# Attention tiles without masked sample columns: sample rows first, and matmuls of 4 rows over their keys

## The chip, the cores and the metric

The kernel runs on all 8 cores of one Trainium2 chip. The cores share nothing while they run: each has its own slice of the prompt and one of the 8 sample sequences. The metric is the device time of the slowest core, in microseconds.

## What is computed

The reference is one inference step of a decoder trunk of two layers, for a prompt of 512 tokens and 8 sample sequences of 4 tokens, which share all weights. Layer 0 has sliding-window attention (12 query heads, 4 key heads, window 128, a learned sink for each head), layer 1 a gated convolution of 3 taps. Both have, in parallel, cross-attention of 4 heads into 256 memory tokens, then an output projection and a squared-ReLU MLP of 4096. Everything is float32.

```python
# token mixer of layer 0, prompt: keys of the block before and of this block
s = einsum("bnqkgd,bnskd->bnkgqs", qb, kb) * HEAD_DIM ** -0.5
pr = _sink_softmax(s, mask, sink)            # 0 <= qpos - kpos < 128
# sample: keys of the cache (128) and of the 4 new tokens
kk = concatenate([kbuf, k]); vv = concatenate([vbuf, v])
# both layers, prompt and sample with their own memory keys mk, values mv
s = einsum("bthd,bmhd->bhtm", q, mk) * HEAD_DIM ** -0.5
o_x = einsum("bhtm,bmhd->bthd", softmax(s), mv)
x = x + concatenate([o_self, o_x]) @ w_out
x = x + square(relu(rms_norm(x) @ w_up)) @ w_down
```

## The kernel before

Each core computes 64 prompt tokens of its own (`OWN`), 4 sample tokens (`ST`) and 2 prompt tokens ahead of its own (`HALO`, for the convolution): T = 70 rows, in this order. The 128 prompt tokens before them (`xhalo`) give keys and values only. Weights stream from HBM in 92 units of 1 MB (`wst`, 128 x 2048) through a ring of 9 buffers, `w_stage`; the DMA of unit n is issued by SyncE once TensorE has finished unit n - 9 (`w_used`). ScalarE rounds each unit to `w_hi` (line 690), VectorE makes the rest, `w_lo` (line 972), and TensorE adds three products for each 128 x 512 piece (lines 338 to 340), so a unit is 12 matmuls. The order of the work on each engine is written out by hand, and semaphores count it.

The part around the change is the attention:

- TensorE, layer 0, from 66 us on. The panel of memory keys and values of layer 1 (`memory(1)`, 16 steps of three matmuls) is cut up to lie between the attention's pieces. `self_score` (line 501): for each of 12 heads one matmul of 70 query rows by 326 key columns: 128 of `xhalo`, 70 of the core's own rows, 128 of the sample's cache. Heads come in pairs, one from rows 0 to 63 of `qT` and `kT` and one from rows 64 to 127. `cross_scores` (line 464): for each of 4 heads 70 x 512, 256 prompt memory tokens and 256 of the sample's. Masks (`mself`, `mx`) take away what a row must not see, so most of the work in the sample's columns is thrown away.
- VectorE, `score` (line 1078): adds the mask, scales, and takes the row's minimum, from PSUM to `p_s` or `p_x`. ScalarE, `exps` (line 753): exponential and row sum. POOL (`normalise`, line 1359) divides `p_s`; VectorE (`cross_normalise`, line 1093) divides `p_x`.
- TensorE turns the probabilities: `turn_p` (lines 507, 509, 513), three blocks of key columns for each of 3 heads; `turn_px` (line 470), four blocks of 128. ScalarE (`probs_out`) or VectorE (`cross_probs`, line 1127) copies them to `pT` and `pxT`. Then `self_values` (lines 522 to 524) and `cross_values` (line 478) add three or four products in `dn`. In layer 0 the four cross heads follow one another, turn, copy, values, and then `out_proj` starts (line 338 with `oT_hi`).
- Layer 1: `cross_scores` stands between the panels 2 and 3 of the convolution's projection; on VectorE scores, normalisations, copies and the convolution's taps (lines 1202 to 1230) lie between the `w_lo` of the units.

Of the kernel before, what the change touches and what calls it, by code (L numbers as in the profile page):

```python
# [19 lines left out]
D = 1024  # L20
# [3 lines left out]
HALO = 2  # L24
# [21 lines left out]
KEYS = H + T + WINDOW  # L46
SROW = KEYS + 2
XKEYS = 2 * NMEM
CONV_IN = 3 * CH + NXH * HD
# [21 lines left out]
B_MX = B_MSELF + KEYS  # L71
B_N = B_MX + XKEYS
# [13 lines left out]
def build_kernel(nc, xm, xh, mem, wst, ca, cb, kcT, vc, xkT, xv, o_y, o_kv, o_kc, o_vc, o_m, o_cv):  # L86
# [18 lines left out]
    p_x, _ = place("p_x", [128, NXH, XKEYS], at=at_mem)  # L105
# [5 lines left out]
    p_s, _ = place("p_s", [128, NQH, SROW])  # L111
# [19 lines left out]
    tT, _ = place("tT", [128, CC, T1 + 2])  # L131
# [5 lines left out]
    kT, _ = place("kT", [128, 2, KEYS])  # L137
# [5 lines left out]
    pT, _ = place("pT", [128, 2, 3, GRP * T])  # L143
# [33 lines left out]
    with ExitStack() as ctx:  # L177
# [19 lines left out]
        pt_a, pt_b, pt_x, pt_x_last, pv = (sem(n) for n in ("pt_a", "pt_b", "pt_x", "pt_x_last", "pv"))  # L197
# [50 lines left out]
        N_X = (NQH, NQH + NXH)  # L248
        E_X = (2, 4)

        def px_out(l, h):

            return (pt_x_last, h - 1) if l and h >= 2 else (pt_x, NXH * l + h + 1)

        def px_parts(l, h):
            return tp_bank((f"px{l}", h))[:, 0:4 * T].rearrange("p (c t) -> p c t", c=4)

        def conv_parts(i):
# [3 lines left out]
            return ((dst[:, :, HALO:HALO + OWN], src[:, :, 0:OWN], None), (dst[:, :, OWN + 2 * HALO:T + 2], src[:, :, OWN:T1], None),  # L262
# [8 lines left out]
        def _(sp):  # L271
# [19 lines left out]
            sp.dma_start(kT[:, :, H + T:KEYS], kcT).then_inc(ld["kc"], 16)  # L291
# [1215 lines left out]
```

## Time and profile before

| | |
|---|---|
| median of 3 runs | 353.55 us (353.54 to 353.87) |
| the profiled execution | 354.08 us, its slowest core's span 352.1 us (cores 348.2 to 352.1) |
| busy, TensorE | 321.8 us, 91% |
| busy, VectorE | 276.1 us, 78% |
| busy, ScalarE | 251.5 us, 71% |
| busy, POOL | 46.3 us, 13% |
| HBM | 100.32 MB read, 0.82 MB written, 287 GB/s over the span |

The span runs from the first to the last instruction of a core; the execution's own time has a little around it. Busy is time in which an engine executes; a matmul's end is modelled, so a busy TensorE is not one at its peak. A timeline row holds the start, the duration, engine and line, output and inputs by their names, shapes, how many instructions it merges, and in brackets how long the engine stood idle before and who released it. In a row of TensorE the stationary operand is given as rows*columns, the moving one as rows x columns; a float32 matmul is two instructions, a transpose one. PEld is the loading of weights, which overlaps.

### The profile page before, as it was taken

What the parts mean: (1) busy time and instruction counts of PE and PEld (TensorE: products, weight loads), DVE (VectorE), ACT (ScalarE), POOL (GpSimd) and SP (SyncE); (2) the same over time, 40 slices, a digit from 0 to 9 for tenths busy, and PEclk for the clock granted to TensorE, in tenths of its full rate; (3) what the DMA queues carried; (4) which work ended last, traced back from release to release, by engine and by line L of the source; (5) the groups of instructions that cost most, each with busy time, mean ns of one, the idle gap of its engine ahead of it and who ended that gap; (6) DMA issues with size and microseconds to landing.
All of it is one profiled execution on the core that took longest, in us unless ns stands there. A gap on an engine that the chain in (4) does not pass through costs nothing.

```text
span 352.1 us, 4048 instructions; the slowest of 8 cores (348.2 to 352.1 us)
## 1 busy us (share of the span) xinstructions
PE 321.8 (91%) x1526; PEld 198.1 (56%) x1526; DVE 276.1 (78%) x277; ACT 251.5 (71%) x285; POOL 46.3 (13%) x48
## 2 busy tenths in 40 slices
PE   1799687999998999999999989987989999999995
PEld 1465376647764666666666545554546666566662
DVE  3368796389578997977798789998888877977782
ACT  3497864787656987797778778877588877797760
POOL 0052394444100930000000000000000000000000
PEclk9999968999999999999999999999999999999999
DMA  6999999830359999999999999999999999999800
GB/s 180 308 330 341 310 354 341 294 130 0 119 191 297 333 287 333 328 330 335 351 339 346 351 343 340 343 326 316 333 316 309 332 343 341 330 347 348 293 2 32
DMA packets 15930, 101.39 MB, mean 288 GB/s; under 512 B 1798, under 2 KB 2822, under 8 KB 4136
## 3 DMA queue, kind: packets, MB, share of 16 engines
q1 hardware_dynamic: 15672, 100.60, 85.4%
q0 software_dynamic: 240, 0.54, 0.4%
q8 instruction: 12, 0.20, 0.2%
q14 instruction: 6, 0.05, 0.1%
HBM read 100.32 MB, written 0.82 MB: 287 GB/s over the span
## 4 chain that ended last, share of the span: by engine, by line
PE 64%; DVE 16%; DMA 8%; POOL 4%; SPq 3%; ACT 2%; issue 1%; ACTq 0%
PE acc L338 12%; PE acc L340 11%; PE acc L339 11%; DVE w_lo L972 9%; PE dn L338 8%; DMA w_stage<-wst 8%; PE dn L339 8%; PE dn L340 8%; POOL s L1313 1%; SPq L276 1%; PE tp L598 1%; POOL s L1315 1%; ACT w_hi L690 1%; DVE x L1145 1%; PE tp L501 1%
## 5 line engine op out<-in xcount | busy, mean ns | idle before, releaser
L972 DVE TENSOR_TENSOR w_lo<-w_stage,w_hi 128x2048 fp32r<-128x2048 f32 x87 | 196.7, 2299 | 27.5 <-ACT w_hi L690 27.5
L690 ACT ACTIVATE w_hi<-w_stage 128x2048 fp32r<-128x2048 f32 (+1 forms) x91 | 165.6, 1851 | 15.3 <-PE acc L340 8.4
L338 PE MATMUL acc<-w_hi,xT_hi 128*70 128x512 f32 (+1 forms) x192 | 77.9, 406 | 6.1 <-DVE w_lo L972 3.1
L340 PE MATMUL acc<-w_lo,xT_hi 128*70 128x512 f32 (+1 forms) x192 | 76.3, 397 | 0.0
L339 PE MATMUL acc<-w_hi,xT_lo 128*70 128x512 f32 (+1 forms) x192 | 76.3, 397 | 0.0
L338 PE MATMUL dn<-w_hi,uT_hi 128*70 128x512 f32 (+1 forms) x128 | 50.6, 395 | 0.0
L339 PE MATMUL dn<-w_hi,uT_lo 128*70 128x512 f32 (+1 forms) x128 | 50.3, 393 | 0.0
L340 PE MATMUL dn<-w_lo,uT_hi 128*70 128x512 f32 (+1 forms) x128 | 50.3, 393 | 0.0
L338 PEld LDWEIGHTS acc<-w_hi,xT_hi 128*70 128x70 f32 (+1 forms) x192 | 27.1, 141 | 25.8 <-issue 6.1
L340 PEld LDWEIGHTS acc<-w_lo,xT_hi 128*70 128x70 f32 (+1 forms) x192 | 27.0, 141 | 18.2 <-issue 0.6
L339 PEld LDWEIGHTS acc<-w_hi,xT_lo 128*70 128x70 f32 (+1 forms) x192 | 27.1, 141 | 14.8 <-issue 0.2
L690 ACT ACTIVATE uT_hi<-tp 128x280 fp32r<-128x280 f32 (+1 forms) x16 | 6.5, 403 | 32.3 <-PE tp L598 32.3
L340 PEld LDWEIGHTS dn<-w_lo,uT_hi 128*70 128x70 f32 (+1 forms) x128 | 17.8, 139 | 12.0
L339 PEld LDWEIGHTS dn<-w_hi,uT_lo 128*70 128x70 f32 (+1 forms) x128 | 17.7, 139 | 11.5
L338 PEld LDWEIGHTS dn<-w_hi,uT_hi 128*70 128x70 f32 (+1 forms) x128 | 17.7, 139 | 11.5
L338 PE MATMUL acc<-w_hi,mT_hi 128*128 128x512 f32 x32 | 16.0, 498 | 3.3 <-DVE w_lo L976 3.3
L976 DVE SCALAR_TENSOR_TENSOR w_lo<-w_stage,con_a,w_hi 128x512 fp32r<-128x512 f32 x16 | 14.1, 946 | 1.7 <-ACT w_hi L690 1.7
L1383 POOL DMA_DIRECT2D o_cv<-z x1 | 0.6, 606 | 107.7 <-DVE z L1216 107.7
L339 PE MATMUL acc<-w_hi,mT_lo 128*128 128x512 f32 x32 | 14.3, 448 | 0.0
L340 PE MATMUL acc<-w_lo,mT_hi 128*128 128x512 f32 x32 | 14.1, 440 | 0.0
L338 PE MATMUL acc<-w_hi,oT_hi 128*70 128x512 f32 (+1 forms) x32 | 12.8, 400 | 1.2 <-DVE oT_lo L1120 1.2
L339 PE MATMUL acc<-w_hi,oT_lo 128*70 128x512 f32 (+1 forms) x32 | 12.6, 393 | 0.0
(150 smaller groups left out, 356.1 us busy)
## 6 DMA issues: line engine op xcount, KB each, us to landing
w_stage<-wst SPq DMA_DIRECT2D x91, 1024.0 KB, 12.9
w_stage<-wst SPq DMA_DIRECT2D x4, 256.0 KB, 6.7
memx<-mem SPq DMA_DIRECT2D x1, 1024.0 KB, 16.3
xhalo<-xh SPq DMA_DIRECT2D x1, 512.0 KB, 9.1
mkT<-xkT SPq DMA_DIRECT2D x2, 256.0 KB, 20.7
xvs<-xv SPq DMA_DIRECT2D x1, 512.0 KB, 16.3
con_b<-cb SPq DMA_DIRECT2D x1, 342.0 KB, 12.8
x<-xm SPq DMA_DIRECT2D x1, 280.0 KB
```

The costliest lines, as they stand in the source:

```text
L276: sp.dma_start(w_stage[:, n % NSTG, :], wst[n]).then_inc(w_in[n % NSTG], 16)
L338: pe.matmul(out, a_hi, w_hi[:, sh, w], start=(first and j == 0), stop=False)
L339: pe.matmul(out, a_lo, w_hi[:, sh, w], start=False, stop=False)
L340: mm = pe.matmul(out, a_hi, w_lo[:, sl, w], start=False, stop=(last and j == KU - 1))
L501: pe.matmul(bank[0:T, 0:KEYS], qT[r, kv // 2 * GRP + g, :], kT[r, kv // 2, :], start=True, stop=True).then_inc(tp_full, 1)
L598: mm = pe.transpose(bank[:, c * rows:(c + 1) * rows], u_act[0:rows, g % 2, c * 128:(c + 1) * 128], ident[0:rows, 0:rows])
L690: return act.activation(out, in_, ACT.Copy, **kw)
L972: ins = dve.tensor_tensor(w_lo[:, n % NSTG, :], w_stage[:, n % NSTG, :], w_hi[:, n % NHI, :].bitcast(f32), ALU.subtract)
L976: ins = dve.scalar_tensor_tensor(w_lo[:, n % NSTG, w], w_stage[:, n % NSTG, w], gains[j], w_hi[:, n % NHI, w].bitcast(f32), ALU.mult, ALU. ...
L1145: dve.tensor_tensor(xs, src[0:rows, :], xs, ALU.add).then_inc(x_add, 1)
L1313: pool.tensor_tensor(t1, k, tab[0:rows, ti, 0, :].unsqueeze(1).broadcast_to([rows, NKV, HD]), ALU.mult)
L1315: ins = pool.tensor_tensor(t2[:, :, 32 * i:32 * i + 32], k[:, :, 32 * (1 - i):32 * (1 - i) + 32], tab[0:rows, ti, 1, 32 * i:32 * i + 32].u ...
```

## The change

The rows now stand as sample (4), own (64), halo (2). This is what the change says in numbers:

- A self score tile has KEYS = 198 columns: 128 of `xhalo` and 70 own. After its matmul (70 x 198) a second one, with the 4 sample query rows as stationary operand, writes the scores against the sample's 128 cache keys over the first 128 columns of rows 0 to 3. A cross score tile holds two heads (`hf`: heads `hf` and `hf` + 2, on one half of the rows) with 256 columns each; for each head a matmul of 70 x 256 and one of 4 x 256 over it.
- The mask of the cross scores is gone. The minimum comes from one reduction of both heads' columns, and ScalarE's exponential reads PSUM; the scale moves into the query gain (two small operations on POOL). The self mask has 198 columns.
- `turn_p` has two blocks instead of three; `turn_px` turns two heads of two blocks each, so there are two turns and two copies a layer instead of four.
- Values: prompt and sample rows have matmuls of their own (66 columns, 4 columns). `cross_values` writes beside the self values, in columns of `dn` from `XC` on.
- The rest follows the order of rows: slices in `conv_parts`, `gate`, `oc`, the outputs (`o_cv` goes out in two DMAs), and `tT`, which nothing used, is gone.

```diff
-KEYS = H + T + WINDOW
+KEYS = H + T
+KALL = KEYS + WINDOW
+XC = GRP * T
...
-                for h in heads:
-                    r = slice(64 * (h % 2), 64 * (h % 2) + 64)
-                    bank = tp_take((f"sx{l}", h), (s_max, N_X[l] + h + 1))
-                    pe.matmul(bank[0:T, :], qxT[r, h // 2, :], mkT[r, l, h // 2, :], start=True, stop=True).then_inc(tp_full, 1)
+                for hf in heads:
+                    r = slice(64 * hf, 64 * hf + 64)
+                    bank = tp_take((f"sx{l}", hf), (s_exp, E_X[l] + hf + 1))
+                    for c in range(2):
+                        out = bank[0:T, c * NMEM:(c + 1) * NMEM]
+                        pe.matmul(out, qxT[r, c, :], mkT[r, l, c, 0:NMEM], start=True, stop=True)
+                        mm = pe.matmul(out[0:ST, :], qxT[r, c, 0:ST], mkT[r, l, c, NMEM:XKEYS], start=True, stop=True)
+                    mm.then_inc(tp_full, 1)
...
+            def cross_values(l, hf):
+                pe.wait_ge(*px_out(l, hf))
+                for c in range(2):
+                    h = 2 * c + hf
+                    out = dn[l][64 * hf:64 * hf + 64, XC + c * T:XC + (c + 1) * T]
+                    for t in range(2):
+                        pe.matmul(out[:, ST:T], zm[:, l, t, 256 + h * HD:256 + (h + 1) * HD], pxT[:, hf, 2 * c + t, ST:T], start=(t == 0), stop=(t == 1))
+                    for t in range(2):
+                        mm = pe.matmul(out[:, 0:ST], xvs[:, l, t, h * HD:(h + 1) * HD], pxT[:, hf, 2 * c + t, 0:ST], start=(t == 0), stop=(t == 1))
+                mm.then_inc(pv, 1)
...
-                pe.matmul(bank[0:T, 0:KEYS], qT[r, kv // 2 * GRP + g, :], kT[r, kv // 2, :], start=True, stop=True).then_inc(tp_full, 1)
+                q = qT[r, kv // 2 * GRP + g, :]
+                pe.matmul(bank[0:T, 0:KEYS], q, kT[r, kv // 2, 0:KEYS], start=True, stop=True)
+                pe.matmul(bank[0:ST, 0:WINDOW], q[:, 0:ST], kT[r, kv // 2, KEYS:KALL], start=True, stop=True).then_inc(tp_full, 1)
...
-                pe.matmul(out, z[:, 1792:2048][:, d], pT[:, kv % 2, 0, :], start=True, stop=False)
-                pe.matmul(out, z[0:T, 1280:1536][:, d], pT[0:T, kv % 2, 1, :], start=False, stop=False)
-                pe.matmul(out, vcs[:, d], pT[:, kv % 2, 2, :], start=False, stop=True).then_inc(pv, 1)
+                old, new, out = (ap.rearrange("p (g t) -> p g t", g=GRP) for ap in (pT[:, kv % 2, 0, :], pT[0:T, kv % 2, 1, :], out))
+                for t, v in ((slice(ST, T), z[:, 1792:2048]), (slice(0, ST), vcs)):
+                    pe.matmul(out[:, :, t], v[:, d], old[:, :, t], start=True, stop=False)
+                    mm = pe.matmul(out[:, :, t], z[0:T, 1280:1536][:, d], new[:, :, t], start=False, stop=True)
+                mm.then_inc(pv, 1)
...
+            def cross_exps(l, hf):
+
+                act.wait_ge(s_max, N_X[l] + hf + 1)
+                for c in range(2):
+                    i = 2 * hf + c
+                    ins = act.activation(p_x[0:T, i, :], tp_bank((f"sx{l}", hf))[0:T, c * NMEM:(c + 1) * NMEM], ACT.Exp,
+                                         bias=smx[0:T, 0, NQH + i:NQH + i + 1], scale=-1.0, accum_out=smx[0:T, 1, NQH + i:NQH + i + 1])
+                ins.then_inc(s_exp, 1)
...
-            mself, mx = con_b[0:T, B_MSELF:B_MSELF + KEYS], con_b[0:T, B_MX:B_MX + XKEYS]
-            def cross_scores(l, p):
-                for h in range(2 * p, 2 * p + 2):
-                    score((f"sx{l}", h), p_x[0:T, h, :], mx, XKEYS, 3.0e38, NQH + h)
+            def cross_scores(l, hf):
+
+                tp_wait(dve, (f"sx{l}", hf))
+                src = tp_bank((f"sx{l}", hf))[0:T, :].rearrange("p (h k) -> p h k", h=2)
+                dve.tensor_reduce(smx[0:T, 0, NQH + 2 * hf:NQH + 2 * hf + 2], src, AX.X, ALU.min).then_inc(s_max, 1)
...
+                g = con_b[0:T, B_HG + HG_QX[l] * HD:B_HG + (HG_QX[l] + 1) * HD]
+                ins = pool.tensor_scalar(g, g, -SCALE, None, ALU.mult)
```

How the order of instructions changes, at three places. The shape at the end of such a row is that of the output: rows x columns.

TensorE, the first pair of self scores in layer 0, with the matmuls of the memory panel around it, before:

```order
L340 MATMUL acc<-w_lo,mT_hi 128x512
L501 MATMUL tp<-kT,qT 70x326 x2
L338 MATMUL acc<-w_hi,mT_hi 128x512
L339 MATMUL acc<-w_hi,mT_lo 128x512
L340 MATMUL acc<-w_lo,mT_hi 128x512
```

and now:

```order
L344 MATMUL acc<-w_lo,mT_hi 128x512
L515 MATMUL tp<-kT,qT 70x198
L516 MATMUL tp<-kT,qT 4x128
L515 MATMUL tp<-kT,qT 70x198
L516 MATMUL tp<-kT,qT 4x128
L342 MATMUL acc<-w_hi,mT_hi 128x512
```

Each head has two matmuls, a wide and a narrow one, and the narrow one of the first head stands before the wide one of the second. The other five pairs have the same form.

TensorE, the first cross scores of layer 0, with a step of the panel and `turn_p(0)` behind them, before:

```order
L464 MATMUL tp<-mkT,qxT 70x512 x2
L338 MATMUL acc<-w_hi,mT_hi 128x512
L339 MATMUL acc<-w_hi,mT_lo 128x512
L340 MATMUL acc<-w_lo,mT_hi 128x512
L507 MATMUL tp<-con_a,p_s 128x70 x3
L509 MATMUL tp<-con_a,p_s 70x70 x3
L513 MATMUL tp<-con_a,p_s 128x70 x3
L464 MATMUL tp<-mkT,qxT 70x512 x2
```

and now:

```order
L470 MATMUL tp<-mkT,qxT 70x256
L471 MATMUL tp<-mkT,qxT 4x256
L470 MATMUL tp<-mkT,qxT 70x256
L471 MATMUL tp<-mkT,qxT 4x256
L342 MATMUL acc<-w_hi,mT_hi 128x512
L343 MATMUL acc<-w_hi,mT_lo 128x512
L344 MATMUL acc<-w_lo,mT_hi 128x512
L522 MATMUL tp<-con_a,p_s 128x70 x3
L524 MATMUL tp<-con_a,p_s 70x70 x3
L470 MATMUL tp<-mkT,qxT 70x256
```

The two matmuls that stood together were on different halves of the rows; the four that stand together now are all on one half, and `turn_p` has one block less.

VectorE, layer 1, from the first cross scores to the taps, before:

```order
L1078 ISA p_x,soft_stats<-tp,con_b 70x512
L1216 TENSOR_TENSOR z<-z 70x256
L972 TENSOR_TENSOR w_lo<-w_stage,w_hi 128x2048
L1083 RECIPROCAL soft_stats<-soft_stats 70x2
...
L1202 TENSOR_SCALAR vT<-tp,con_b 128x2x2
L1093 TENSOR_TENSOR p_x<-p_x,soft_stats 70x1024
L972 TENSOR_TENSOR w_lo<-w_stage,w_hi 128x2048
L1083 RECIPROCAL soft_stats<-soft_stats 70x2
L1127 COPY pxT<-tp 128x280
L1093 TENSOR_TENSOR p_x<-p_x,soft_stats 70x1024
L1127 COPY pxT<-tp 128x280
```

and now:

```order
L1107 TENSOR_REDUCE soft_stats<-tp 70x2
L1224 TENSOR_TENSOR z<-z 70x256
L979 TENSOR_TENSOR w_lo<-w_stage,w_hi 128x2048
L1090 RECIPROCAL soft_stats<-soft_stats 70x2
L1107 TENSOR_REDUCE soft_stats<-tp 70x2
...
L1210 TENSOR_SCALAR vT<-tp,con_b 128x2x2
L1100 TENSOR_TENSOR p_x<-p_x,soft_stats 70x512
L979 TENSOR_TENSOR w_lo<-w_stage,w_hi 128x2048
L1090 RECIPROCAL soft_stats<-soft_stats 70x2
L1136 COPY pxT<-tp 128x280
L1100 TENSOR_TENSOR p_x<-p_x,soft_stats 70x512
```

Two reductions stand where four scores were (they come two by two), the normalisations have half the columns, and the second copy is gone.

## Rows read from the trace of the kernel before

**Rows 1.** The page: the chain that ended last, by engine.
```profile
PE 64%; DVE 16%; DMA 8%; POOL 4%; SPq 3%; ACT 2%; issue 1%; ACTq 0%
```

**Rows 2.** Windows by stage, core 1; the columns stand in the first line.
```profile
core 1: us, PE busy (x) PEld busy (x) DVE busy (x) ACT busy (x) POOL busy (x), PEclk, DMA share, GB/s
115.00:200.00 85.00, 84.60 (x391) 51.54 (x390) 72.00 (x39) 66.96 (x54) 11.21 (x8) 1.00 0.99 332
220.00:240.00 20.00, 18.45 (x115) 11.11 (x114) 19.48 (x38) 14.50 (x23) 0.61 (x1) 1.00 1.01 334
40.00:60.00 20.00, 14.84 (x50) 11.03 (x49) 18.37 (x23) 12.49 (x23) 15.30 (x12) 0.77 1.02 340
66.00:96.00 30.00, 29.32 (x183) 17.84 (x182) 22.39 (x51) 23.66 (x56) 11.09 (x11) 1.00 0.30 106
```

**Rows 3.** Timeline of ScalarE, end of layer 0's MLP.
```profile
197.02 1.92 ACT L690 ACTIVATE w_hi<-w_stage 128x2048 fp32r<-128x2048 f32 x1 [0.60 <-DMA w_stage<-wst]
```

**Rows 4.** Timeline of TensorE, self scores: two pairs of heads, and heads alone.
```profile
66.28 0.77 PE L501 MATMUL tp<-kT,qT 64*70 64x326 f32 x4
...
66.98 0.50 PE L338 MATMUL acc<-w_hi,mT_hi 128*128 128x512 f32 x1
...
67.89 0.77 PE L501 MATMUL tp<-kT,qT 64*70 64x326 f32 x4
...
73.07 0.76 PE L501 MATMUL tp<-kT,qT 64*70 64x326 f32 x2
74.51 0.49 PE L501 MATMUL tp<-kT,qT 64*70 64x326 f32 x1 [0.68 <-DVE soft_stats L1078]
```

**Rows 5.** Timeline of TensorE, the values of the first key head.
```profile
81.69 0.57 PE L522 MATMUL dn<-pT,z 128*64 128x210 f32 x2
...
82.09 0.52 PE L523 MATMUL dn<-pT,z 70*64 70x210 f32 x2
...
82.45 0.52 PE L524 MATMUL dn<-pT,vcs 128*64 128x210 f32 x2
82.90 0.50 PE L338 MATMUL acc<-w_hi,mT_hi 128*128 128x512 f32 x1
```

**Rows 6.** Timeline of TensorE, four transposes between panel matmuls.
```profile
90.96 0.40 PE L340 MATMUL acc<-w_lo,mT_hi 128*128 128x512 f32 x1
91.19 0.41 PE L470 MATMUL tp<-con_a,p_x 70*128 70x70 f32 x4
91.41 0.47 PE L338 MATMUL acc<-w_hi,mT_hi 128*128 128x512 f32 x1
```

**Rows 7.** Groups by shape, 60 to 97 us: busy us, mean ns.
```profile
L1359 POOL TENSOR_TENSOR p_s<-p_s,soft_stats 70x978 f32<-70x978 f32 x4 | 7.2, 1816 | 5.1 <-DVE soft_stats L1083 5.1
```

**Rows 8.** Timeline of TensorE, around the second cross scores.
```profile
77.01 0.50 PE L338 MATMUL acc<-w_hi,mT_hi 128*128 128x512 f32 x1
...
78.47 1.08 PE L464 MATMUL tp<-mkT,qxT 64*70 64x512 f32 x4
79.48 0.50 PE L338 MATMUL acc<-w_hi,mT_hi 128*128 128x512 f32 x1
```

**Rows 9.** Timeline of TensorE, start and end of layer 0's cross tail.
```profile
92.18 0.41 PE L470 MATMUL tp<-con_a,p_x 70*128 70x70 f32 x4
...
95.83 0.45 PE L338 MATMUL acc<-w_hi,oT_hi 128*70 128x512 f32 x1
```

**Rows 10.** Timeline of VectorE, layer 1: score, `w_lo`, normalisation, copy.
```profile
222.56 0.69 DVE L1078 CUSTOM_DVE_ANT_0 p_x<-tp,con_b 70x512 f32<-70x512 f32 x1
...
224.13 2.28 DVE L972 TENSOR_TENSOR w_lo<-w_stage,w_hi 128x2048 fp32r<-128x2048 f32 x1
...
228.02 1.21 DVE L1093 TENSOR_TENSOR p_x<-p_x,soft_stats 70x1024 f32<-70x1024 f32 x1
...
231.43 0.42 DVE L1127 COPY pxT<-tp 128x280 f32<-128x280 f32 x1
```

**Rows 11.** Timeline of TensorE, layer 1: cross scores, and a later wait.
```profile
221.45 1.94 PE L464 MATMUL tp<-mkT,qxT 64*70 64x512 f32 x8
...
231.58 0.42 PE L338 MATMUL acc<-w_hi,xT_hi 128*70 128x512 f32 x1 [1.52 <-DVE w_lo L972]
```

More of the change, by code:

```diff
@@ L473, in cross_values @@
-            def cross_values(l, h):
-                pe.wait_ge(*px_out(l, h))
-                r, c = slice(64 * (h % 2), 64 * (h % 2) + 64), h // 2
-                for t in range(4):
-                    v = zm[:, l, t, 256 + h * HD:256 + (h + 1) * HD] if t < 2 else xvs[:, l, t - 2, h * HD:(h + 1) * HD]
-                    mm = pe.matmul(dn[l][r, c * T:(c + 1) * T], v, pxT[:, h % 2, t, :], start=(t == 0), stop=(t == 3))
+                for hf in heads:
[6 more added lines that the diff above has]
+                    mm.then_inc(tp_full, 1)
@@ L564, in _ @@
             pe.wait_ge(ld["xv"], 16)
-            for h in range(NXH):
-                if h + 1 < NXH:
-                    turn_px(0, h + 1)
-                if h == 0:
-                    pe.wait_ge(o_lo, 1)
-                cross_values(0, h)
+            turn_px(0, 1)
+            cross_values(0, 0)
+            cross_values(0, 1)
             def out_proj(l, rows):
@@ L664, in _ @@
             panel(("conv", 2), U_CONV + 4, T, between=queries)
-            cross_scores(1, range(NXH))
+            cross_scores(1, (0, 1))
             panel(("conv", 3), U_CONV + 6, T, between=lambda: turn_v(1))
@@ L670, in values @@
                 pe.wait_ge(x_add, 4)
-                for h in range(2):
-                    cross_values(1, h)
-                    turn_px(1, h + 2)
+                cross_values(1, 0)
+                turn_px(1, 1)
             def last_turns():
@@ L936, in _ @@
             split_hi(U_OUT[1], U_OUT[1] + 1)
-            for h in range(2, NXH):
-                tp_wait(act, ("px1", h))
-                act.wait_ge(pv, NKV + NXH + h - 1)
-                copy(pxT[:, h % 2, :, :], px_parts(1, h)).then_inc(pt_x_last, 1)
+            tp_wait(act, ("px1", 1))
+            act.wait_ge(pv, NKV + 2)
+            copy(pxT[:, 1, :, :], px_parts(1, 1)).then_inc(pt_x_last, 1)
             tp_wait(act, ("v", 2))
@@ L1135, in _ @@
             self_lo(1)
-            for h in range(1, NXH):
-                cross_probs(0, h)
-            attn_lo(oT_lo[:, 6:8, :], dn[0][:, 0:2 * T].rearrange("p (c t) -> p c t", c=2), oT_hi[:, 6:8, :], 3)
+            cross_probs(0, 1)
+            attn_lo(oT_lo[:, 6:8, :], cross_out(0, T), oT_hi[:, 6:8, :], 3)
             split_lo(12)
@@ L1295, in _ @@
                                              hgain(g, rows)[:, 32 * (1 - hf):32 * (1 - hf) + 32], ALU.mult)
+            for l in range(2):
+                g = con_b[0:T, B_HG + HG_QX[l] * HD:B_HG + (HG_QX[l] + 1) * HD]
+                ins = pool.tensor_scalar(g, g, -SCALE, None, ALU.mult)
             ins.then_inc(tabs, 1)
@@ L1382, in _ @@
             pool.wait_ge(v_done, 3)
-            pool.dma_start(o_cv, z[OWN - 2:T1, 0:1536].rearrange("p (i two c) -> p i two c", two=2, c=256)[:, :, 1, :]).then_inc(out_a, 16)
-            pool.wait_ge(out_a, 16 * 4)
+            for i, r in enumerate((T1 - 2, ST - 2)):
+                pool.dma_start(o_cv[2 * i:2 * i + 2], z[r:r + 2, 0:1536].rearrange("p (i two c) -> p i two c", two=2, c=256)[:, :, 1, :]).then_inc(out_a, 16)
+            pool.wait_ge(out_a, 16 * 5)
 def kernel(**inputs):
@@ L1456 @@
             cb[:, B_HG + i * HD:B_HG + (i + 1) * HD] = g[None, :]
-        main = np.concatenate([own, smp, halo])
+        main = np.concatenate([smp, own, halo])
         cb[0:T, B_ROPE:B_ROPE + 2 * HD] = rope(main)
```

150 lines of the change are left out of this document (70 added, 80 removed).

## The prediction

> **What bounds the kernel now.** I read the cores first: core 1 is the slowest by some 1.6 us, and the two dies run alike, so nothing is disturbed. The chain of work that ended last is TensorE for 64% and VectorE for 16%, with 8% of transfers [rows 1]. The windows by stage show where that holds. From 66 to 96 us (attention of layer 0) TensorE is busy for 29.32 of 30 us and the DMA share is 0.30, so there the next weights wait for TensorE and not the other way round. From 115 us on the share is 0.99 to 1.01 [rows 2], and at 197 us ScalarE still waits 0.60 us for a weight unit [rows 3]: the transfers only just keep up. But each is issued when TensorE frees a buffer, so what layer 0's attention gains or loses moves both and is not absorbed. In the convolution layer (220 to 240 us) VectorE is busy for 19.48 of 20 us [rows 2], and TensorE waits 1.52 us for its `w_lo` [rows 11].
>
> **Self scores (layer 0).** A float32 matmul is two instructions. Two of 210 columns take 0.36 us [rows 5], 0.85 ns a column and instruction, so 198, 128, 256 and 326 columns cost 0.17, 0.11, 0.22 and 0.28 us each. Two heads, four instructions of 326 columns, take 0.70 us from 66.28 to 66.98; their rows last 0.77 us, and those of one head alone, two instructions, 0.76 [rows 4]. So two heads on different halves of the rows run at once. The 0.70 is 2 x 0.28 plus about 0.15 that the array pays around them. Rows 5 split it: `L524` x2 (stationary 128*64) stream for 0.36 us and the next matmul (128*128) starts after 0.45, 0.09 later; and the first two of a group take 0.40 where the later take 0.36, a weight load that nothing hides. Four transposes (70*128) between matmuls of 128*128 take 0.22 us, with nothing around them [rows 6]. [...] The built program gives the new matmuls of 4 rows a tile of 64x32, where their neighbours have 64x128. [...]
>
> I take it that each change between these two costs 0.10 us, as in rows 5, and that no second head overlaps a first one across it. A head is then 0.05 (load) + 0.34 + 0.10 + 0.22 + 0.10 = 0.80 us, a pair 1.60 instead of 0.70. The bounds are 0.70 (nothing is emptied) and 1.60; I take the upper, because rows 5 and 6 are the nearest thing to it. From 66.28 us on: 12 heads x 0.80, four steps of the memory panel at 0.91 (66.98 to 67.89 [rows 4]) and the turn of the memory keys, 0.40 (four transposes of 128 columns by rows 6), 13.65 us. So the cross scores start at 79.9.
>
> VectorE's `w_lo`, for which heads 9 to 11 wait now (0.68 us at 74.51 [rows 4]), is covered then. The score reads on VectorE, the exponentials on ScalarE and POOL's normalisation (1.8 us each for 978 columns [rows 7], about 1.1 for 594) get shorter. All three are ahead of TensorE by then: I cost them at nothing. If TensorE did not slow down, they would be worth that 0.68 us and little more.
>
> **Cross scores (layer 0).** Now two pairs of heads, 1.01 us each with both row halves at work (78.47 to 79.48 [rows 8]). After: a tile holds two heads of one row half, each 256 columns and then 4 rows of 256: 2 x (0.05 + 0.44 + 0.10 + 0.44 + 0.10) = 2.2 us, twice, with other work between. The first ends at 82.1, where the next step starts at 77.01 now: +5.1 us. The second adds 1.2: +6.3.
>
> **Turns and values (layer 0).** `turn_p` loses 3 of 9 transposes at 0.055 to 0.06 us [rows 6]: 4 x -0.18 = -0.7. Values: 6 instructions of 210 columns, 1.21 us from 81.69 to 82.90 [rows 5], become 4 of 198 (0.68), 4 of 12 columns and the 0.15 around them. One of 12 columns can hardly be quicker than its 64-column load, 0.05; bounds 0.01 and 0.06. Together 1.02: 4 x -0.19 = -0.75. The tail, 92.18 to 95.83 us [rows 9], is turn, copy by VectorE, values, four times in ping-pong. After: one turn (0.23) and two value groups of 16 short instructions at 0.054, with both copies done in time, and 0.25 around them: 2.2 us instead of 3.65, -1.45. The output projection starts at 95.83 + 6.3 - 0.7 - 0.75 - 1.45 = 99.2 us. **Layer 0: +3.3 us**, rounded down for the wait it covers.
>
> **Layer 1.** VectorE saves two scores (0.69 us each, 0.6 net of what neighbours overlap; four of 512 columns become two reductions of 512, which I price as the scores; bounds 0.45 and 0.85), 0.6 in each of two normalisations of 1.21, and one copy of 0.42, 0.35 net: 2.8 us [rows 10]. Against that, the first reduction waits for 2.2 us of matmuls instead of 1.1 and starts 1.3 us later, at 223.9; the two tiles need 4.4 us of TensorE instead of 1.9 [rows 11]. Followed through: reduction, gate and `w_lo` (2.2) end at 227.0, 0.7 later than now; TensorE's next unit (twelve matmuls of 0.23 [rows 6]) ends at 228.8, so the turn of v and VectorE's copy of it come at 229.1, 1.3 us late; the next `w_lo` ends at 232.3 (231.4 now); then a normalisation at half width and a missing copy give back 0.9. Near 239.5 both lines meet: **layer 1: +0.2 us**, its gain eaten by slower scores.
>
> **Elsewhere, at nothing.** The masks lose 640 of 838 columns, 0.18 MB; at 340 GB/s [rows 2] that is at most 0.5 us of gain, and the chain runs through POOL where it would fall. POOL's two added scalings stand before 20 us, where it waits; `o_cv` in two pieces ends long before the last wait. The MLPs are untouched: the order of the rows costs nothing.
>
> **Sum.** 354.08 + 3.3 + 0.2 = 357.6 us for the profiled execution. That one lies 0.53 above the median, 353.55, so I forecast a median of **357.0 us**. Its own range, from the bounds (some 40 changes of tile at 0.07 to 0.12 each, the 16 short value instructions, the reduction), is 355.0 to 359.0.
>
> **Rivals.**
> - *The array isn't emptied, both row halves stay full (it ends faster).* [...] Then a pair stays at 0.70 and a cross tile costs 1.9 us; the cross scores start at 75.1 (two waits shorter) and the projection at 93.3: -2.5. In layer 1 the second tile starts when the first is nearly issued, TensorE needs 2.7 us for both, and VectorE keeps 1.6 of its 2.8. Time 353.55 - 4.1 = 349.5 us. Against it: rows 5. It decides if a change costs under about 0.03 us. Chance 0.10.
> - *The changes cost, but each row half empties by itself.* Pairs 0.80, cross tiles 2.2: layer 0 -1.6, layer 1 -1.0: 350.9 us. No row shows the halves apart at a change; chance 0.06.
> - *The clock falls.* From 40 to 60 us TensorE has waits and a mean clock of 0.77; from 66 to 96 us it has 1.00 [rows 2]. With the array half empty in the scores it may fall there too: a stretch at half speed costs 2 to 4 us more: 360 us. Chance 0.08.
>
> **How the numbers follow.** A measurement of this kernel tells about 0.2%, 0.7 us, from no change. Forecast 0.76, of which 0.05 lies within 0.7 us of 353.55, since my gains on values, turns and tail may be too small a sum; the rivals 0.10, 0.06 and 0.08. Faster 0.16, same 0.05, slower 0.79. The range takes in the third rival and reaches down to the second: 350.5 to 360.5. The likeliest's own range, 355.0 to 359.0, stands beside it.
>
> **What would show it.** On TensorE a pair of self scores takes 1.6 us, in four separate groups, with the 4-row matmuls about 0.1 us away from their neighbours; a cross tile takes 2.2 us; the first projection matmul starts near 99 us; values take 1.0 us a group. In layer 1 TensorE spends 4.4 us on cross scores, VectorE stands idle about 1 us before its copy of v, and the stage's last `w_lo` is where it was. A pair at 0.7 to 0.8 us, or a projection before 95.8 us, makes the prediction wrong; a clock below 1.00 between 66 and 96 us would be the third rival.

## The result, and the profile after

The changed kernel takes **371.74 us** (median of 4 runs, 370.10 to 372.55), against 353.71 for the kernel before beside it: a ratio of 1.0483, 95% interval 1.0437 to 1.0529, some 17 to 18 us slower. The prediction said slower, 357.0 us, and its range ended at 360.5. Its direction holds, its size does not.

The page of the changed kernel (the profiled run took 371.64 us; core 6 is its slowest): the span, TensorE's busy time, the granted clock in 40 slices, and the chain by engine, which answers to [rows 1].

```profile
span 369.4 us, 4062 instructions; the slowest of 8 cores (353.2 to 369.4 us)
...
PE 340.9 (92%) x1546; PEld 207.5 (56%) x1546; DVE 268.1 (73%) x262; ACT 248.1 (67%) x280; POOL 44.8 (12%) x51
...
PEclk9999998975557999999999999999999999999999
...
PE 69%; DVE 13%; DMA 7%; POOL 4%; ACT 2%; SPq 2%; issue 1%; ACTq 0%
```

TensorE's part of the chain has grown from 64 to 69%, and the row of the clock has a hole of about four slices of 9 us, from within layer 0's attention to the output projection behind it. The cores of the same run, span and mean clock:

```profile
core 0: 360.0 us, clock 0.969
core 1: 359.5 us, clock 0.974
core 2: 369.0 us, clock 0.943
core 3: 361.4 us, clock 0.962
core 4: 353.2 us, clock 0.990
core 5: 359.4 us, clock 0.969
core 6: 369.4 us, clock 0.943
core 7: 367.1 us, clock 0.952
```

All eight run the same instructions, and yet they lie 16 us apart. So one reads two cores beside each other. Windows of core 4, then of core 6 (columns as in [rows 2]):

```profile
76.00:96.00 20.00, 20.00 (x136) 12.84 (x136) 10.15 (x19) 12.36 (x31) 5.08 (x5) 1.00 0.17 57
96.00:116.00 20.00, 18.55 (x94) 11.05 (x93) 15.74 (x16) 13.35 (x14) 0.82 (x2) 1.00 0.79 274
```

```profile
76.00:96.00 20.00, 20.00 (x69) 10.58 (x67) 8.25 (x13) 7.04 (x21) 3.91 (x4) 0.55 0.10 41
96.00:116.00 20.00, 20.00 (x89) 14.57 (x89) 6.26 (x7) 6.59 (x10) 1.04 (x1) 0.51 0.16 52
```

TensorE is busy for all of 76 to 96 us on both, but core 6 issues 69 matmuls there and core 4 136. Core 6's clock has two levels there: 1.00 from 76 to 78 us, 0.50 from 79 to 115, 1.00 from 116 on. So a mean of 0.55 over 20 us is 2 x 0.45 x 20 = 18 us at half clock, and 0.51 is another 19.6: 37.6 us in all. Every core's time at half clock between 76 and 116 us, worked out in the same way:

| core | 4 | 1 | 0 | 5 | 3 | 7 | 2 | 6 |
|---|---|---|---|---|---|---|---|---|
| us at half clock | 0 | 10.4 | 13.6 | 17.2 | 20.4 | 30.8 | 37.6 | 37.6 |
| span, us | 353.2 | 359.5 | 360.0 | 359.4 | 361.4 | 367.1 | 369.0 | 369.4 |

From 66 to 76 us all eight have 1.00, and so had all eight of the kernel before from 66 to 116 us. The spans follow the time at the lower clock: from core 4 to core 6, (369.4 - 353.2) / 37.6 = 0.43 us lost for each us of it. Spans differ by some us from other causes as well (348.2 to 352.1 in the kernel before). Measured in the stage alone, from the first self score to the first cross score of layer 1, core 4 takes 158.29 us and core 6 175.10: 16.81 / 37.6 = 0.45, and each of the other six cores that fall comes to 0.45 in the same way. The kernel's time is that of its slowest core, and all four executions have at least one core with a span of 368 to 370 us and a mean clock near 0.94, though not the same one: cores 2 and 6, then 3, then 3, then 4 and 7. (On some chips used below whole dies have a low clock later on: in `onehalf` cores 0 to 3 have 0.81 to 0.82 from 116 to 200 us and cores 4 to 7 1.00, and in the kernel before beside it the mean clocks are 0.86 to 0.88 and 0.98 to 1.00, so times there are read against the kernel before beside them, and the clock from 76 to 96 us is the measure.)

Core 4, whose clock held, shows what the change costs by itself. Its TensorE timeline: a pair of self scores and what follows it, the last score with the first cross tile and what follows, one group of values, and the end of the cross tail.

```profile
64.13 0.55 PE L515 MATMUL tp<-kT,qT 64*70 64x198 f32 x2
64.61 0.38 PE L516 MATMUL tp<-kT,qT 64*4 64x128 f32 x2
64.92 0.55 PE L515 MATMUL tp<-kT,qT 64*70 64x198 f32 x2
65.40 0.38 PE L516 MATMUL tp<-kT,qT 64*4 64x128 f32 x2
...
77.26 0.38 PE L516 MATMUL tp<-kT,qT 64*4 64x128 f32 x2
77.57 0.65 PE L470 MATMUL tp<-mkT,qxT 64*70 64x256 f32 x2
78.15 0.59 PE L471 MATMUL tp<-mkT,qxT 64*4 64x256 f32 x2
78.67 0.65 PE L470 MATMUL tp<-mkT,qxT 64*70 64x256 f32 x2
...
79.77 0.50 PE L342 MATMUL acc<-w_hi,mT_hi 128*128 128x512 f32 x1
...
91.70 0.55 PE L534 MATMUL dn<-pT,z 128*64 128x198 f32 x2
...
92.70 0.50 PE L342 MATMUL acc<-w_hi,mT_hi 128*128 128x512 f32 x1
...
94.50 0.41 PE L480 MATMUL tp<-con_a,p_x 70*128 70x70 f32 x4
...
96.62 0.45 PE L342 MATMUL acc<-w_hi,oT_hi 128*70 128x512 f32 x1
```

Where two heads stood in one group of four instructions [rows 4], there are now four groups of two. A head takes 64.92 - 64.13 = 0.79 us, a head of a cross tile 78.67 - 77.57 = 1.10 and the whole tile 79.77 - 77.57 = 2.20, a group of values 1.00, the tail from its second turn on 2.12. The rows show the stationary operand, 64*70 or 64*4, and not the tile of an instruction in the array. That stands in the program of the run: `after` as built gives a tile of 64x128 to its 20 wide score matmuls and of 64x32 to its 20 narrow ones. Core 4 of the kernel before, to compare with: first self score, start of the projection, first cross score of layer 1, and on VectorE the last pair of `w_lo`.

```profile
63.88 0.77 PE L501 MATMUL tp<-kT,qT 64*70 64x326 f32 x4
...
93.42 0.45 PE L338 MATMUL acc<-w_hi,oT_hi 128*70 128x512 f32 x1
...
219.00 1.94 PE L464 MATMUL tp<-mkT,qxT 64*70 64x512 f32 x8
...
232.54 4.49 DVE L972 TENSOR_TENSOR w_lo<-w_stage,w_hi 128x2048 fp32r<-128x2048 f32 x2
```

And VectorE of core 4 in layer 1 with the change, to set beside [rows 10] (`L1107` is the reduction, `L979` a `w_lo`, `L1210` the copy of v):

```profile
224.72 0.69 DVE L1107 TENSOR_REDUCE soft_stats<-tp 70x2 f32<-70x512 f32 x1 [1.31 <-PE tp L471]
...
229.97 0.36 DVE L1210 COPY vT<-tp 128x128 f32<-128x128 f32 x2 [1.37 <-PE tp L653]
...
235.93 4.49 DVE L979 TENSOR_TENSOR w_lo<-w_stage,w_hi 128x2048 fp32r<-128x2048 f32 x2
```

VectorE, which had no such wait there, now waits 1.31 us for cross scores and 1.37 for the turn of v. From the first cross score (222.42) to the last pair of `w_lo` are 13.51 us; on the same core before they were 13.54 (219.00 to 232.54).

### The profile page after: what moved, and what is told of

It reads as the page before. It is cut to its first block, busy times and chain, and to the rows that moved or that the text cites. A ratio compares the mean times of both kernels' runs of the same rounds, so it can differ in the third digit from the quotient of the medians.

```text
span 369.4 us, 4062 instructions; the slowest of 8 cores (353.2 to 369.4 us)
## 1 busy us (share of the span) xinstructions
PE 340.9 (92%) x1546; PEld 207.5 (56%) x1546; DVE 268.1 (73%) x262; ACT 248.1 (67%) x280; POOL 44.8 (12%) x51
## 4 chain that ended last, share of the span: by engine, by line
PE 69%; DVE 13%; DMA 7%; POOL 4%; ACT 2%; SPq 2%; issue 1%; ACTq 0%
PE acc L342 13%; PE acc L344 12%; PE acc L343 12%; DVE w_lo L979 8%; PE dn L342 7%; PE dn L343 7%; PE dn L344 7%; DMA w_stage<-wst 7%; PE tp L470 2%; PE tp L515 2%; PE tp L471 1%; POOL s L1324 1%; PE tp L606 1%; PE dn L534 1%; ACT w_hi L695 1%; POOL s L1326 1%
## 5 line engine op out<-in xcount | busy, mean ns | idle before, releaser
L979 DVE TENSOR_TENSOR w_lo<-w_stage,w_hi 128x2048 fp32r<-128x2048 f32 x87 | 197.0, 2303 | 25.6 <-ACT w_hi L695 25.6
L695 ACT ACTIVATE w_hi<-w_stage 128x2048 fp32r<-128x2048 f32 (+1 forms) x91 | 165.6, 1851 | 15.2 <-PE acc L344 10.4
L342 PE MATMUL acc<-w_hi,mT_hi 128*128 128x512 f32 x32 | 17.2, 537 | 2.7 <-DVE w_lo L983 2.7
L344 PE MATMUL acc<-w_lo,mT_hi 128*128 128x512 f32 x32 | 15.0, 468 | 0.0
L342 PE MATMUL acc<-w_hi,oT_hi 128*70 128x512 f32 (+1 forms) x32 | 13.8, 430 | 1.1 <-DVE oT_lo L1129 1.1
L343 PE MATMUL acc<-w_hi,oT_lo 128*70 128x512 f32 (+1 forms) x32 | 13.5, 421 | 0.0
```

Source lines behind the costliest of these rows:

```text
L342: pe.matmul(out, a_hi, w_hi[:, sh, w], start=(first and j == 0), stop=False)
L343: pe.matmul(out, a_lo, w_hi[:, sh, w], start=False, stop=False)
L344: mm = pe.matmul(out, a_hi, w_lo[:, sl, w], start=False, stop=(last and j == KU - 1))
L695: return act.activation(out, in_, ACT.Copy, **kw)
L979: ins = dve.tensor_tensor(w_lo[:, n % NSTG, :], w_stage[:, n % NSTG, :], w_hi[:, n % NHI, :].bitcast(f32), ALU.subtract)
```

## Experiments

The stretch to explain is the one from 76 us on. Two things distinguish the new scores from the old: the tile changes four times for a pair of heads while only one half of the rows is at work (the second head starts 0.79 us after the first), and the added matmuls have a stationary operand of 64*4, where the wide ones have 64*70 and the panel's 128*128. (A change of tile is counted here where TensorE goes into the 64x32 tile or out of it; in the rows, between 64*70 and 64*4, or from 64*4 to the panel. That such a change empties the array, as the expectations have it, is the theory's word: the runs show times and clocks. The step from the scores to the panel's 128x128 is in every kernel. The expectations of `cross4` and `selfpair` speak of 48, 24 and 16 changes; counted in this way it is 24, 12 and 8 in layer 0.) The first is the theory (**theory A** in the later expectations); rivals are the few columns, one row half alone, the mere length of the stage, and at the end the number of changes alone. Beside the times, the kernels are compared by one row, the clock from 76 to 96 us, core by core. A kernel marked *partly computed* leaves out the attention named with it.

**No change of tile (partly computed: all prompt attention is lost).**

```diff
-pe.matmul(bank[0:ST, 0:WINDOW], q[:, 0:ST], kT[r, kv // 2, KEYS:KALL], ...)
+pe.matmul(bank[0:T, 0:WINDOW], q[:, 0:T], kT[r, kv // 2, KEYS:KALL], ...)
-mm = pe.matmul(out[0:ST, :], qxT[r, c, 0:ST], mkT[r, l, c, NMEM:XKEYS], ...)
+mm = pe.matmul(out[0:T, :], qxT[r, c, 0:T], mkT[r, l, c, NMEM:XKEYS], ...)
```

> The changed kernel, but its narrow score matmuls (self and cross, both layers) have all 70 rows as stationary operand instead of the 4 sample rows; they write over the prompt rows' scores too, so the prompt's attention is not computed. Same number of instructions and same columns streamed; no change of tile. Theory A (each change between tiles 64x128 and 64x32 empties the array for 0.10 us and keeps the two row halves apart; the lower clock follows from that stretch of the kernel): a pair of self scores 0.70 to 0.80 us, granted clock 1.00 from 60 to 96 us on all cores, time 349 to 350.5 us. Rival B (the clock falls for another part of the change, the short values, the fewer masked columns or the single row half of the cross tiles): pairs as in A, but the clock stays at half in attention on some cores and the time is 360 us or more.

Measured: 350.68 us, ratio 0.9877 (0.9838 to 0.9916) to the kernel before; clock 1.00 from 76 to 96 us on all eight cores, spans 344.9 to 348.6. With the same number of score instructions and more rows in them, the kernel stands at 0.9877 of the kernel before where the change stands at 1.0483, some 21 us quicker. Everything else in the change (values, turns, fewer columns for VectorE and POOL) is together a gain.

**32 rows instead of 4 (partly computed: the attention of prompt rows 4 to 31 is lost).** The same diff with 32 for `T`; the stationary operand of the narrow matmuls is 64*32, and in this run's program as built their tile is still 64x32.

> The changed kernel, but the narrow score matmuls have 32 rows instead of 4 (they overwrite 28 prompt rows' scores, so part of the prompt's attention is not computed). The tile is 64x32 as with 4 rows, so every change of tile stays. Theory A1 (it is the emptied array and the halves kept apart that lower the clock): pairs 1.6 us, clock as low as in the changed kernel, 368 to 372 us. Theory A2 (it is that only 4 columns of the array work): pairs 1.6 us but a clock of 1.00, 356 to 358 us.

Measured: 374.07 us (363.18 to 375.55); all eight cores fall, to 0.62 to 0.74 from 76 to 96 us. The execution with 363.18 us is the one in which no core has a mean clock below 0.969, so none of the long falls. A stationary operand of 32 columns instead of 4 does not keep the clock up: that there are only 4 is not the cause.

**4 rows in the self scores alone (partly computed: the prompt's cross-attention is lost).** Only the second pair of lines of the first diff.

> The changed kernel with 4-row matmuls in the self scores alone; the narrow cross matmuls of both layers have 70 rows and overwrite the prompt's cross scores, so the prompt's cross-attention is not computed. Theory A: pairs 1.6 us, and the cross tiles 1.9 us each in layer 0; at full clock 355 to 356 us. If the clock is lowered by the self scores it falls between 66 and 80 us as in the changed kernel and the time is 362 us or more; if by the cross scores, it stays at 1.00.

Measured: 370.90 us, ratio 1.0459 (1.0389 to 1.0528). Three of eight cores fall (cores 2, 3 and 6); the slowest, core 6:

```profile
76.00:96.00 20.00, 20.00 (x69) 12.89 (x69) 8.25 (x14) 6.89 (x20) 3.27 (x3) 0.53 0.07 31
```

So the twelve self heads are enough for a fall (two of the three last 34 us), though on fewer cores here than in the change.

**The same work with the pairs put side by side** (complete work: self and cross).

```diff
-for each head: wide; 4 rows
+for bank, q, k in parts:
+    pe.matmul(bank[0:T, 0:KEYS], q, k[:, 0:KEYS], start=True, stop=True)
+for bank, q, k in parts:
+    pe.matmul(bank[0:ST, 0:WINDOW], q[:, 0:ST], k[:, KEYS:KALL], ...)
...
+for rows, keys in ((T, slice(0, NMEM)), (ST, slice(NMEM, XKEYS))):
+    for c in range(2):
+        for hf in range(2):
+            pe.matmul(banks[hf][0:rows, ...], qxT[r, c, 0:rows], mkT[r, l, c, keys], ...)
```

(The first line stands for the loop of the change. Both cross tiles of layer 0 are taken together, before the first turn.)

> The changed kernel, its work complete, with the two heads of a pair side by side: both wide matmuls, then both narrow ones; and the two cross tiles likewise, four wide, then four narrow. Two changes of tile a pair instead of four, and both row halves at work in each. Theory A: a pair takes 0.05 + 0.34 + 0.10 + 0.22 + 0.10 = 0.8 us instead of 1.6, all cross scores of a layer 2.0 instead of 4.4; if the clock holds, 350 to 351 us, faster than the kernel before; if the narrow matmuls alone lower it, pairs of 0.8 us at full clock, but cores with half clock after 77 us, and 355 us or more. Rival (the halves are not kept apart by the order, a narrow matmul just costs): pairs stay near 1.6 us and the time above 365 us.

> paired once more (complete work: self and cross scores both as wide, wide, ..., 4 rows, 4 rows, ...). Theory: clock 1.00 in attention on all cores, 0.985 to 0.992 of the kernel before; about 350.6 us on a quiet chip. Rival (its first interval was luck of the chip): within 0.2% of the kernel before.

Measured: 350.62 us, ratio 0.9879 (0.9837 to 0.9920), and on another chip 353.19 against 356.72, ratio 0.9896 (0.9859 to 0.9933). It computes all that the change does, in another order, and is quicker than both kernels. TensorE's timeline of core 1, second time:

```profile
65.79 0.56 PE L517 MATMUL tp<-kT,qT 64*70 64x198 f32 x4
66.28 0.38 PE L519 MATMUL tp<-kT,qT 64*4 64x128 f32 x4
66.59 0.50 PE L342 MATMUL acc<-w_hi,mT_hi 128*128 128x512 f32 x1
...
74.00 0.56 PE L517 MATMUL tp<-kT,qT 64*70 64x198 f32 x4 [0.97 <-DVE soft_stats L1086]
...
75.88 2.05 PE L470 MATMUL tp<-mkT,qxT 64*70 64x256 f32 x16 [0.21 <-DVE soft_stats L1086]
...
92.48 0.45 PE L342 MATMUL acc<-w_hi,oT_hi 128*70 128x512 f32 x1
...
220.45 2.05 PE L470 MATMUL tp<-mkT,qxT 64*70 64x256 f32 x16
```

and its window:

```profile
76.00:96.00 20.00, 19.95 (x151) 14.55 (x151) 12.85 (x20) 13.31 (x31) 7.89 (x5) 1.00 0.21 78
```

Groups of four again: both row halves run at once, and a pair with two changes of tile takes 66.59 - 65.79 = 0.80 us instead of 1.58. TensorE now waits 0.97 us for VectorE's score, as it did before [rows 4]. From the first self score to the projection are 26.69 us; before, on core 1, 29.55 (66.28 to 95.83 [rows 4, 9]). On this core most of it is lost again: from the projection to the first cross score of layer 1 are 127.97 us (92.48 to 220.45), where before they were 125.62 (95.83 to 221.45 [rows 9, 11]). In the MLP of layer 0 ScalarE waits for weight units seven times here, 6.7 us in all, where before the waits were 1.0 us. The order of the scores is not what does it: in `paired`, the same program on another chip, the core waits 0.4 us in all and takes 125.80 us over the same way, so there the gain arrives almost whole. The longest wait of `paired_b`:

```profile
197.20 1.91 ACT L696 ACTIVATE w_hi<-w_stage 128x2048 fp32r<-128x2048 f32 x1 [1.36 <-DMA w_stage<-wst]
```

**Only the self scores side by side, one row half without changes, and the cross scores alone.** The first kernel is complete work. The second is partly computed (prompt attention and the scores of key heads 1 and 3 are lost), the third too (the prompt's self attention is lost).

```diff
 selfpair: the first hunk of the diff above alone
 onehalf: 70 rows as in the first experiment, and
-r = slice(64 * (kv % 2), 64 * (kv % 2) + 64)
+r = slice(0, 64)
 cross4: 70 rows in the self scores alone
```

> As rows70 (the 4-row score matmuls have 70 rows, so there is no change of tile in the scores and the prompt's attention is not computed), and the self scores of both heads of a pair are taken from rows 0 to 63 of the array, so two heads can no longer run at once and the second key head's scores are not computed. Theory A (the clock falls where the array is emptied by changes of tile AND works with one row half alone): no change of tile, so no half clock in attention; a pair takes about 1.15 us instead of 0.70, six pairs cost 2.7 us, time about 353.4 us (352 to 355). Rival B (one row half alone, without any emptying, is enough for the clock to fall): half clock for 10 us or more in attention on several cores, time above 359 us. Rival C (the falls are a matter of how long the stage of scores lasts, as much as of its kind): some cores with up to 10 us at half clock, 354 to 358 us.

> The counterpart of self4: the self scores' narrow matmuls have 70 rows (no change of tile there; the prompt's self attention is not computed), the cross scores keep the 4-row matmuls of the change. Theory A with self4's result (twelve self heads, 48 changes of tile between 64 and 80 us, suffice for the fall): the two cross tiles of layer 0 are only 16 changes of tile in two pieces of 2.2 us with panel matmuls between, and should not bring it down: clock 1.00 in attention, time rows70's 350.7 plus about 1 to 2.5 us for changes of tile in both layers, 352 to 353.5 us. Rival (any stretch of two microseconds with changes of tile brings the clock down): half clock for 10 us or more in attention on some cores, 358 us or more, and possibly a fall in layer 1 at 222 us as well.

> Complete work: the change with only the self scores reordered (wide, wide, 4 rows, 4 rows), cross scores as in the change. Theory A: 24 changes of tile instead of 48 in the self scores, the heads of a pair side by side, so no fall of the clock there, as in paired; the cross scores cost what they do in cross4. About 1 to 2.5 us above paired's 350.6: 351.5 to 353.5 us, clock 1.00 in attention. Rival (the cross tiles alone bring the clock down): 358 us or more.

Measured beside 375.91 us for the kernel before: 375.80, 375.67 and 378.10 us. The kernel before itself takes 22 us more here, so these times tell little; the clock is 1.00 from 76 to 96 us on all eight cores of all three. But nothing shows that the change itself falls on this chip, so they were run again beside it.

> The changed kernel once more, unchanged, as a control beside the three that follow on the same chip. Theory A: half clock for 10 us or more in attention on most cores, wherever it runs, 368 to 374 us. If this chip shows no fall for it on cores that run undisturbed, then the absence of a fall in the kernels beside it says nothing of their instructions.

> The same kernel as onehalf, beside a control this time (narrow score matmuls of 70 rows, so no change of tile and no prompt attention; both heads of a pair from rows 0 to 63, so the second key head's scores are not computed). Theory A: no half clock in attention where the control has it, 353 to 354 us. Rival B (one row half alone is enough): half clock in attention as in the control, 359 us or more.

> The same kernel as cross4, beside a control (70 rows in the narrow self scores, the prompt's self attention not computed; cross scores as in the change). Theory A: no half clock in attention, 352 to 354 us. Rival: half clock as in the control, 358 us or more.

> The same kernel as selfpair, beside a control (complete work; self scores reordered as wide, wide, 4 rows, 4 rows, cross scores as in the change). Theory A: no half clock in attention, 351.5 to 354 us. Rival: half clock as in the control, 358 us or more.

Measured, beside 364.63 us for the kernel before: the change 379.84, `onehalf_b` 363.12, `cross4_b` 363.98, `selfpair_b` 364.93. All four lie above their expected times, as the kernel before lies above its 353.7 us. The windows of core 2 of the change, and then of core 2 of `onehalf_b`:

```profile
76.00:96.00 20.00, 20.00 (x65) 11.09 (x64) 7.95 (x12) 6.34 (x18) 2.61 (x3) 0.52 0.04 15
```

```profile
76.00:96.00 20.00, 20.00 (x144) 14.73 (x143) 10.40 (x15) 12.28 (x26) 4.12 (x4) 1.00 0.21 80
```

The change falls on all eight cores (0.52 to 0.74 from 76 to 96 us), the three others on none of 24. (The expectation of `after_c` below puts the start of the falls within the self scores, from 61 us on. In the profile's own time the clock is 1.00 from 66 to 76 us on every core that falls. By windows of 1 us, the falls of the change, its repetitions, `rows32` and `self4` begin between 76 and 83 us: 14 to 16 us behind the first self score, and 1 to 3 behind the last.) A row half alone, with TensorE busy throughout and no change of tile, holds the clock; so do the 4-row cross scores of layer 0 without the self ones, and the change with only its self scores reordered. The cross scores of layer 1, eight changes in 4.4 us, bring no fall either: in the first profile of the change all eight cores have 1.00 from 200 to 300 us.

**Number of changes, or row halves kept apart?** `split4` (complete work) cuts each self score in two by keys: four changes a pair, both halves filled. `pairhalf` (partly computed: the scores of key heads 1 and 3 are lost) keeps two changes a pair with one half alone.

```diff
 split4, on the paired self scores (shortened):
+for c in range(2):
+    w, n = slice(c * KEYS // 2, (c + 1) * KEYS // 2), slice(c * WINDOW // 2, (c + 1) * WINDOW // 2)
     for bank, q, k in parts: wide, keys w
     for bank, q, k in parts: 4 rows, keys KEYS + n
 pairhalf, on the paired self scores:
-r = slice(64 * (kv % 2), 64 * (kv % 2) + 64)
+r = slice(0, 64)
```

> Control: the changed kernel once more beside the next two. Every theory: half clock for 10 us or more beginning within the self scores (from 61 us on) on most of the eight cores, 368 us or more.

> Complete work: selfpair with every score matmul cut in two by key columns, 99 and 99, 64 and 64, so that a pair has four changes of tile as in the change, but both row halves are filled at each step (wide, wide, 4 rows, 4 rows, wide, wide, 4 rows, 4 rows); the fixed cost of two changes and two exposed loads comes on top, about 0.2 to 0.3 us a pair, 1.2 to 1.8 us in all. Theory N (the number of changes of tile in a short stretch brings the clock down): half clock beginning in the self scores on several cores, as in after_c. Theory H (the row halves kept apart, with changes of tile, bring it down): no fall beginning there, about 1.5 us above selfpair, 353 to 355 us on a quiet chip.

> selfpair with both heads of a pair taken from rows 0 to 63 of the array (the second key head's scores are not computed): two changes of tile a pair and one row half at work throughout, as long a stage of scores as in the change less some 0.2 us a pair. Theory N: no fall of the clock beginning in the self scores, 355 to 357 us on a quiet chip. Theory H: half clock beginning there on several cores, as in after_c. If neither this nor split4 falls, both together are needed.

Measured beside 360.40 us: the change 377.16, ratio 1.0332 (1.0173 to 1.0490), seven of eight cores fall; `split4` 363.63, ratio 1.0097 (1.0057 to 1.0137), one core falls; `pairhalf` 364.82, ratio 1.0110 (1.0050 to 1.0169), none. The core of `split4` that falls, core 5:

```profile
76.00:96.00 20.00, 20.00 (x97) 10.51 (x94) 9.38 (x19) 8.13 (x27) 4.62 (x4) 0.66 0.13 49
```

So neither theory holds alone. Halves apart without the many changes did not do it on 16 cores (`onehalf_b`, `pairhalf`); four changes a pair with full halves did it on one of 8; both together on 22 of 24 in three runs of the change. All kernels by this row:

| kernel | changes of tile a self pair | row halves | us a pair | cores below 1.00, 76 to 96 us |
|---|---|---|---|---|
| the change, three times | 4 | apart | 1.58 | 7, 8, 7 of 8 |
| 32 rows | 4 | apart | 1.6 | 8 of 8 |
| self alone | 4 | apart | 1.58 | 3 of 8 |
| `split4` | 4 | together | 1.06 | 1 of 8 |
| `pairhalf` | 2 | apart | 1.34 | 0 of 8 |
| paired, selfpair, five times | 2 | together | 0.80 | 0 of 40 |
| `onehalf`, twice | 0 | apart | 1.26 | 0 of 16 |
| cross alone (`cross4`), twice | 0 (4 a cross tile) | apart in cross | 0.70 | 0 of 16 |
| before, 70 rows | 0 | together | 0.70 | 0 of 16 |

**What is the order of the cross scores worth?**

> selfpair once more beside paired (only the self scores reordered; the cross scores as in the change, tile by tile with four changes each). Theory: no fall in attention; slower than paired by what the halves kept apart cost in four cross tiles of 2.2 instead of 1.0 to 1.2 us, 1 to 2.5 us: 351.5 to 353 us on a quiet chip, 0.993 to 0.999 of the kernel before. Rival: the cross order is hidden (VectorE or the transfers cover it), same as paired within 0.5 us.

Measured beside `paired_b` on one chip: 356.14 against 356.72, ratio 0.9983 (0.9963 to 1.0004), where `paired_b` has 0.9896. With the self scores alone put right, the change is worth nothing that can be told; the cross order is worth 0.87%, 3.1 us. By the two intervals that can be about 1.6 to 4.6 us, so it is not told apart from the 1 to 2.5 expected; the rival, that it is hidden, is refuted. Of these, 2.15 us lie in layer 0 (first self score to projection on core 1: 28.84 against 26.69 us).

## Why the prediction was wrong

- **What bounds the kernel** was right: in attention TensorE does (busy for 20 of 20 us), and what it loses there is carried on (core 4: the projection 3.20 us late, layer 1's first cross score 3.42). What it gains is carried on too in `paired` (2.83 us in attention on core 1, 2.65 left at layer 1), less so on the chip of `paired_b`.
- **Self scores.** A change of tile was priced at 0.10 us, halves kept apart: a head 0.80, measured 0.79; a pair 1.60, measured 1.58. From the first score to the cross scores: forecast 13.62 us (66.28 to 79.9), measured 13.44 on core 4. The rivals in which the array is not emptied (0.70 a pair), or each half by itself (0.80), are refuted on this step. That the array is emptied was the author's reading of [rows 5] and [rows 6]; no run shows what it does at a change, only that a pair takes 0.71 us in `rows70` without one, 0.80 in `paired_b` with two, and 1.58 with four and the halves apart.
- **Cross scores** 2.2 us a tile, measured 2 x 1.10. **Values** 1.02 us a group, measured 1.00. **Tail** 2.2, measured 2.12. Together: first self score to projection 32.9 us forecast (66.28 to 99.2), 32.49 measured. Layer 0 was to lose 3.3 us; on core 4 it loses 2.95 (32.49 against 29.54 before, 63.88 to 93.42).
- **Layer 1** was to lose 0.2 us; it gains 0.03. The wait before the copy of v, about 1 us forecast, is 1.37. The first reduction was to start 1.3 us later; from the first cross score it starts 2.30 us on instead of 1.12, so 1.18 later. The four cross heads take 4.4 us as forecast.
- **The sum at full clock** was therefore right in size: +3.5 forecast, and core 4's span is +3.1 (353.2 against 350.1). That is one core, and cores at full clock differ by some us (348.2 to 352.1 in the kernel before); the stages above carry the reading more than this span does.
- **The step that failed** is the clock. The sum has it at nothing, and the only place where it is priced is the third rival: "With the array half empty in the scores it may fall there too: a stretch at half speed costs 2 to 4 us more: 360 us. Chance 0.08." Its place was nearly right (the falls begin at or just behind the first cross tile, not in the self scores). Its ground was not enough: with one row half alone and no change of tile, `onehalf` holds 1.00 on 16 cores of 16. Its price was far too low, and a chance of 0.08 is little for what came in every execution. At 0.43 us each, the price of 2 to 4 us was that of 5 to 9 us at half clock; the falls last 10 to 38 us, go on through panel and value matmuls that had 1.00 before, and the slowest of eight cores counts: 37.6 us at half clock, 16.2 us of span more than core 4. The chance was taken as if a busy TensorE were safe: the row with the low clock (40 to 60 us [rows 2]) has waits (busy for 14.84 of 20 us) and the row without has hardly any (29.32 of 30). Here the clock falls with TensorE recorded as busy for 20 of 20 us.

Shown: the four changes of tile a pair are what all kernels with a fall have in common, and the clock holds once two of them are undone, with the row halves together (40 cores of 40) or apart (8 of 8). Not settled: what the chip reacts to in these changes; why a core falls for 10 us and its neighbour for 38; what share the separated halves have beside the number of changes (one core of eight in `split4` is too few to size it); whether the length of the scores adds to it, as no kernel has pairs of 1.58 us without the four changes (`pairhalf` comes nearest with 1.34); and why the clock stays low for up to 38 us once ordinary panel matmuls run.

## What to carry to other kernels

Before adding narrow matmuls beside wide ones, as here 64*4 beside 64*70, look at the tile that the program gives each: group those of one tile, all heads and both row halves first of one kind and then of the other, so that the tile changes once a group and not at every matmul. In this kernel the same 4-row trick is worth -1.0 to -1.2% in that order and +4.8% in the other. Where they can't be grouped, price the clock as a case of its own, by its slowest core of all (a span of 369.4 us here, beside 353.2 on the core that held), and don't take "busy" in the profile as a sign that it holds: core 6 was busy for 20.00 of 20 us at 0.55.

## What the runs showed of the hardware

- TensorE's granted clock fell to half (0.50 from 78 to 114 us on core 2 of `after_b`, a mean of 0.52 from 76 to 96) behind some 14 us of self scores with four changes of tile a pair, panel matmuls between them, without idle time of TensorE in the records from 66 us on. It came back only after 10 to 38 us, different from core to core of one program.
- A change of tile cost 0.09 to 0.10 us here (0.09 by [rows 5]; a pair is 0.70 us without a change, 0.80 with two changes, one of them in the place of the step to the panel). Most of the loss without the clock is the overlap of the row halves, by an estimate from these times: of the 0.78 us between 1.58 and 0.80 a pair, two changes at 0.10 account for 0.2.
- At half clock a cross group of two matmuls took 1.12 us instead of 0.65 (core 6 of the change, from one head to the next; the clock is 1.00 from 76 to 78 us and 0.51 from 78 to 79):

```profile
76.94 0.65 PE L470 MATMUL tp<-mkT,qxT 64*70 64x256 f32 x2
77.52 0.59 PE L471 MATMUL tp<-mkT,qxT 64*4 64x256 f32 x2
78.04 1.12 PE L470 MATMUL tp<-mkT,qxT 64*70 64x256 f32 x2
79.09 1.01 PE L471 MATMUL tp<-mkT,qxT 64*4 64x256 f32 x2
```
